# Prompt attention: transposes one unit and products two units behind the scores, in place of the same unit and one unit

**Profile.** How to read it: one execution, slowest core, us unless ns; L and a number is a source line. 1 busy time by engine, 2 the same in 40 slices (tenths; PEclk the granted TensorE clock), 3 DMA queues, 4 the chain that set the end, 5 groups by cost and what they waited for, 6 DMA issues and landing times. The chain is left out here.

```text
span 1920.2 us, 34835 instructions
## 1 busy us (share of the span) xinstructions
PE 1590.1 (83%) x12815; PEld 1158.1 (60%) x12815; DVE 777.1 (40%) x1860; ACT 512.7 (27%) x1283; POOL 210.2 (11%) x309
## 2 busy tenths in 40 slices
PE   4999997688878979878699888886777789798875
PEld 3888886577756745444578765664344467554443
DVE  1888752356642321111214336666655432311112
ACT  2111483123320111111222114777322210211110
POOL 0110000311210141111200000000000001311110
PEclk8999996888868989989799997999788889899987
DMA  3777773410005869998436461000899947599995
GB/s 129 245 254 252 257 262 131 159 67 5 5 4 228 340 249 423 423 423 370 177 132 195 167 233 46 1 2 12 330 390 390 389 160 317 225 424 424 423 418 191
DMA packets 130921, 445.20 MB, mean 232 GB/s; under 512 B 22033, under 2 KB 27666, under 8 KB 112722
## 3 DMA queue, kind: packets, MB, share of 16 engines
q1 hardware_dynamic: 114562, 423.05, 57.9%
q0 software_dynamic: 11008, 17.89, 2.5%
q10 hardware_dynamic: 5200, 2.23, 0.4%
HBM read 426.97 MB, written 44.42 MB: 245 GB/s over the span
## 5 line engine op out<-in xcount | busy, mean ns | idle before, releaser
L447 PE MATMUL proj_acc<-h_gdn,proj_w 128*128 128x272 f32 x1024 | 238.3, 395 | 13.8 <-DMA proj_w<-in_gdn_w 13.8
L447 PEld LDWEIGHTS proj_acc<-h_gdn,proj_w 128*128 128x128 f32 x1024 | 196.0, 192 | 54.9 <-DMA proj_w<-in_gdn_w 14.2
L2038 PE MATMUL moe_acc<-moe_weights_gu,mix 128*64 128x256 f32 x1024 | 135.1, 430 | 34.0 <-DMA moe_weights_gu<-in_w_gate_up 32.3
L2407 PE MATMUL nfront_acc<-mix,nfront_w 128*128 128x272 f32 x640 | 151.9, 397 | 0.0
L2038 PEld LDWEIGHTS moe_acc<-moe_weights_gu,mix 128*64 128x64 f32 x1024 | 88.8, 156 | 85.1 <-issue 58.5
L2407 PEld LDWEIGHTS nfront_acc<-mix,nfront_w 128*128 128x128 f32 x640 | 122.8, 193 | 26.0 <-issue 0.4
L2038 PE MATMUL moe_acc<-moe_weights_gu,moe_room 128*64 128x256 f32 x1024 | 115.4, 384 | 13.9 <-issue 13.9
L2038 PEld LDWEIGHTS moe_acc<-moe_weights_gu,moe_room 128*64 128x64 f32 x1024 | 82.3, 138 | 52.8 <-issue 26.9
L301 DVE TENSOR_REDUCE first_sums<-proj_raw 128x2560 f32 (+1 forms) x32 | 98.6, 3080 | 29.5 <-DMA proj_raw<-in_cmp_pool 29.5
L301 DVE TENSOR_REDUCE nsa_past_c<-nfront_raw 128x64 f32<-128x2048 f32 x20 | 45.7, 2286 | 121.4 <-DMA nfront_raw<-in_cmp_pool 121.4
L2835 ACT ACTIVATE patt_p<-patt_p,patt_neg_max 128x512 f32<-128x512 f32 (+3 forms) x128 | 70.3, 550 | 29.1 <-DVE patt_neg_max L2736 29.1
(11 more groups left out here) (552 smaller groups left out, 2691.0 us busy)
## 6 DMA issues: line engine op xcount, KB each, us to landing
moe_weights_gu<-in_w_gate_up SPq DMA_DIRECT2D x64, 2048.0 KB, 31.1
moe_weights_down<-in_w_down SPq DMA_DIRECT2D x64, 1024.0 KB, 32.5
ring_rest_kv<-in_slc_pool SPq DMA_DIRECT2D x184, 256.0 KB, 8.1
proj_raw<-in_cmp_pool SPq DMA_DIRECT2D x176, 256.0 KB, 3.7
nfront_raw<-in_cmp_pool SPq DMA_DIRECT2D x80, 256.0 KB, 3.3
ring_kv_first<-in_slc_pool SPq DMA_DIRECT2D x72, 256.0 KB, 7.9
proj_w<-in_gdn_w SPq DMA_DIRECT2D x32, 512.0 KB, 4.3
nfront_w<-in_nsa_w SPq DMA_DIRECT2D x20, 512.0 KB, 3.2
```

The lines of the kernel that those rows point to most:

```text
L447: mm = pe.matmul(acc[s][:, a, 0:HALF], w[s][:, k, :], g.hT[:, k, a * HALF:(a + 1) * HALF], start=(k == 0), stop=(k == KT - 1))
L2038: mm = pe.matmul(gu_bank[m][H, 0:FF], ln.xT[:, k, H], w.gu[:, k, m * FF:(m + 1) * FF], start=(k == 0), stop=(k == KT - 1))
L2407: mm = pe.matmul(acc[s][:, a, 0:HALF], w[s][:, k, :], g.hT[:, k, a * HALF:(a + 1) * HALF], start=(k == 0), stop=(k == KT - 1))
```

**Starting point.**

- median of three runs: 1920.76 us (1918.63 to 1923.81)
- profiled execution, its own time: 1922.09 us
- its span in the trace: 1920.2 us
- PE busy: 1590.1 us, 83%
- DVE busy: 777.1 us, 40%
- ACT busy: 512.7 us, 27%
- prompt attention, first matmul to last `put`: 1146.3 to 1340.5 us
- its loop, first `turns` to last `put`: 1177.8 to 1340.5 us

**Reference program.**

```python
s_c = jnp.einsum('btkgd,bckd->bkgtc', qg, kc)
p_c = masked_softmax(s_c, c_end[None, :] <= qpos[:, None])
o_c = jnp.einsum('bkgtc,bckd->btkgd', p_c, vc)
...
p_s = masked_softmax(s_s, m_s)
o_s = jnp.einsum('bkgtm,bktmd->btkgd', p_s, kv_s[..., 1, :].reshape(B, NSA_KV_HEADS, T, n * SEL_BLOCK, NSA_HD))
...
p_w = masked_softmax(s_w, (dpos >= 0) & (dpos < WINDOW) & (win_pos[None, :] >= 0))
o_w = jnp.einsum('bkgtl,blkd->btkgd', p_w, wkv[:, :, 1])
return (gates[..., 0:1] * o_c.reshape(shp) + gates[..., 1:2] * o_s.reshape(shp)
        + gates[..., 2:3] * o_w.reshape(shp))
```

**Change tried.** On PE, `turns` and `multiply` each move one unit back with respect to `score`: after `score(u + 1)` come the products of unit u−2 and the transposes of unit u−1. ACT's copies and puts move back in the same way. `turns(0)` and `copies(0)`, which stood ahead of the loop, are now in its first lap, and behind the loop there are one more `multiply`, `turns`, `put` and `copies`. DVE's loop and all buffer counts stay, and so does the number of instructions.

```diff
                 after(pe, act_c_exp, "copied 1", 0)
-                turns(0)
                 for u in range(1, units):
                     if u + 1 < units:
                         score(u + 1)
-                    multiply(u - 1)
-                    turns(u)
+                    if u >= 2:
+                        multiply(u - 2)
+                    turns(u - 1)
+                multiply(units - 2)
+                turns(units - 1)
                 multiply(units - 1)
...
                 exps(1)
-                copies(0)
                 for u in range(1, units):
                     if u + 1 < units:
                         exps(u + 1)
-                    put(u - 1)
-                    copies(u)
+                    if u >= 2:
+                        put(u - 2)
+                    copies(u - 1)
+                put(units - 2)
+                copies(units - 1)
                 put(units - 1)
```

**Forecast.** A ring of waits between engines was taken to bound the loop. Laps −5.65, beginning −4.1 and end +2.3 sum to −7.4 us, giving 1913.4 us, 0.39% less; range 1909 to 1918.5.

**Outcome.** The edit saved 0.64% of the run time.

The changed kernel takes 1909.3 us (median of 13 runs, 1901.0 to 1916.9) beside 1923.1 us for the kernel before in the same series. The ratio is 0.9936, with a 95% interval of 0.9921 to 0.995: 0.64% faster, or 12.3 us (9.6 to 15.2); the two medians lie 13.9 us apart, within that interval. The forecast was faster, with 7.4 us. The sign and the mechanism held; the gain is five microseconds larger than the sum said, and outside the 5.1 to 9.2 us that the sum's bounds allowed. The time still lies in the prediction's range (1909 to 1918.5), but by 0.3 us only and with luck: in this series the kernel before measured 2.4 us more than the median that the forecast was counted from.

The account below looks back on a forecast made before the run.

Parts of the forecast that it names:

- What bounds the loop: In the loop, no engine is full and no transfer matters; a ring of waits between engines sets the time.
- The first rival: PE's own work becomes the loop's bound: t=3 laps of 6.2 us or less, some 1897 us; chance 5%.
- the step: On PE, the fourth transpose must wait for ACT's first copy, since three banks serve four parts; some 0.3 us.
- The laps: Laps of t=3, t=2 and t=1 lose ACT's idle time ahead of the copies, t=0 gains none: −5.65 us.
- The steps at which the tile gets smaller: Three times in the loop, ACT and PE handle the larger part of the unit before: 0.65 us lost together.
- The beginning: At the loop's start, scores of unit 3 come earlier: −4.1 us, the middle of −4.54 and −3.7.
- the bound for the higher clock: At the loop's beginning, the gain if PE runs at its higher clock level: −4.54 us.
- The reason: At the loop's beginning, scores of unit 2 can start at about 1176.6 us, no longer behind unit 0's transposes at 1181.42.
- The end: Behind the last scores, one more unit of products, transposes and copies with nothing beside it: +2.3 us.
- The slower rival: PE stays at its lower clock in the first laps, 4.5 us more per t=3 lap; 1931 us with four; chance 4%.
- Nothing comes out: The stage gets shorter, but the beginning gains little or what follows gives some back: 1918 to 1921 us; chance 13%.

Follow-up runs that it names:

- The put moved: Changed kernel with ACT's put of unit u-2 behind the copies of unit u-1: ratio 0.9921 to the kernel before, t=3 laps 6.21 us.
- two banks: Changed kernel with the loop's transposes rotating over two PSUM banks in place of three: laps 6.85, 5.75, 4.66 and 3.56 us, stage 165.3 us.
- the copies moved: Changed kernel with ACT's order put, copies, then exponentials of unit u+1: ratio 0.9886 to the kernel before, t=3 laps 6.09 us.
- the beginning undone: Changed kernel with transposes and copies of unit 0 put back ahead of the loop: stage 158.3 us, t=3 laps 6.37 us.
- the transposes moved alone: Kernel before with transposes and copies one unit behind the scores, products of the same unit right behind them: 1991.7 us.

**Why the prediction was right, and where it was off.**

*What bounds the loop.* Right. PE's large wait for DVE was not what the change was worth; ACT's wait in front of the copies was, except that this wait was read too short, as the next point says. The first rival (1897 us) fell: laps of 6.37, not 6.2, with the wait in front of the fourth transpose, as the step said. The put moved, two banks and the copies moved each confirm a piece of this path.

*The laps: −5.65 us forecast, −9.5 measured.* This term was mis-sized, and it is the larger part of the five missing microseconds. The step that failed: I took the 0.28 us from the put's start to the first copy at t=0 for the engine's own pace, with 0.03 us as the gap behind the put's end. ACT's next instruction can in fact start 0.16 us after the put's start, that is 0.1 us before the row of the put ends. The trace of before had this pace too: the first three copies of the lap in the earlier trace rows start 0.17 and 0.16 us apart (1318.21, 1318.39, 1318.55). So before the change the first copy waited for PE's transposes in every lap, t=0 too, and by 0.12 us more than the idle time in the earlier trace rows says. 0.12 us in 28 laps is 3.4 of the 3.8 us. A lap of t=0 was forecast unchanged and went from 3.54 to 3.40. The kernel before with its put moved shows that t=0 never depended on the put. The steps at which the tile gets smaller cost two longer laps each and not one (twice 5.66 in place of 5.38 at the first), but a smaller amount in each: beside the laps of the smaller tile the three steps cost 0.25 us more than before, where the sum had 0.65. That is about the rest of the 3.8.

*The beginning: −4.1 forecast, −4.5 measured.* The number held, at the bound for the higher clock, though PE was at the lower level up to 1178.0 us, with scores of 3.78 us. What the sum set aside for the lower clock was hardly spent. From the first exponential of unit 2 to the first copy it was 2.95 us (1174.94 to 1177.89), against 2.84 in the sum, so the slow scores cost 0.1 us and not up to 0.45. The transposes began at 1175.63, well ahead of the copies, and the fourth took 0.63 us, as at the higher level, so they cost nothing. The reason held by half: with only the beginning undone, 2.2 us came back and not 4.5.

*The end: +2.3 forecast, +2.2 measured.* One step of 2.32 us more, as read from the earlier trace rows.

*The slower rival.* The clock was at 1.00 from the scores of unit 3 on in the changed kernel. In its price the rival was not idle talk: where PE's gaps grow, as in the transposes moved alone, the clock did fall and cost some 2 us in a lap of t=3. *Nothing comes out* fell by the interval.

What stays open: the stage explains 11.8 of the 12.3 us, and the rest is within the interval. How often the end of the changed kernel runs at the lower clock over many executions isn't known; its one profile shows 1.00, and six of the eight variants show the lower level there. Each kernel's laps and stage come from one profile.

**What to carry to other kernels.**

When a wait is moved off one engine, follow each engine's own queue to the instruction that is late next: here it was ACT's order, and putting the copies ahead of the exponentials was worth as much again in the stage (11.8 us) as the change. An instruction that starts with "no idle time" behind a short one may still have waited for something; compare the distance of the two starts with the same pair in another place. Software lags come in sets: transposes one unit behind were useless without products two behind, and the other order on ACT without the lag.

**What the runs showed of the hardware.**

On ACT a copy can start before the row of the instruction ahead of it ends: 0.16 us after the start of a put of 0.26 us. At the end of the stage, where PE works in bursts of 1 us or so between copies, its granted clock sometimes falls to the lower level (0.50), and a step of products, transposes and copies then takes 3.3 us (1324.68 to 1327.97 in the kernel with the beginning undone) in place of 2.32:

```profile
1324.68 1.12 PE L2694 MATMUL patt_out<-patt_pT,nsa_v_rows 128*64 128x128 f32 x8 [0.37 <-ACT patt_pT L2847]
...
1327.97 1.12 PE L2694 MATMUL patt_out<-patt_pT,nsa_v_rows 128*64 128x128 f32 x8 [0.37 <-ACT patt_pT L2847]
```
